# Splitting the S5 output stage in two, loading one stage ahead, and a two-level chunk scan, in an eight-core encoder layer on Trainium2

## What was changed

Tables of stage 0 are stored by ACT instead of SP, W as soon as it is made. The first x tile is loaded in stage 0. w_in comes in three DMAs (k and v, q, u). The `Us` stores get one semaphore for each quarter. The first attention pair and the mask are loaded in stage A, into the top of SBUF, where the buffers of own tiles lie that are free by then. VD, VDT, Xs, the masks and mD come in stage B. Wl comes in two halves. At the end of C1 POOL copies the powers A^1 to A^15 into VD and A^16 into A512. The scan is two-level, in place in `G2`: 15 steps on 8 runs of 16 chunks at once, 7 steps between the runs, then the entering state's part added in each run. The outputs are split: the Toeplitz part of all groups runs beside the scan, and goes to `yall`; the states are copied to Xs (5 copies on DVE, 3 on ACT), and the state part follows (even groups, then odd ones, 6 banks) and is added by DVE. ACT takes the eviction of YT and, raw, of T0; POOL masks T0. y goes out by one DMA of 2 KB rows per group, in another layout, and stage E reads it in pieces of 256 bytes.

```diff
         def sp_0(e):
...
-            sp_c0_store(e)
+            e.dma_start(out=xt[0][:], in_=xext.ap()[0:TA, :].rearrange("(st p) d -> p st d", p=128)).then_inc(s_xt[0], 16)
...
-        def sp_c0_store(e):
+        def act_c0_store(e):
             e.wait_ge(s_a32, 9)
             e.dma_start(out=P8_s.ap(), in_=P8[:].rearrange("p a q k -> p (a q k)")).then_inc(s_tab, 16)
+            e.wait_ge(s_wn, 2)
+            e.dma_start(out=W_s.ap()[:, 1:3].rearrange("p a q n -> p (a q n)"), in_=Wt[:].rearrange("p a q n -> p (a q n)")).then_inc(s_tab, 16)
...
         def sp_a(e):
...
+                if ti == NTA + 5:
+                    first_pair_free(e)
+                    kq_load(e, 0)
...
         def pool_a(e):
-            e.dma_start(out=win_b[:], in_=w_in.ap().rearrange("(kc p) n -> p kc n", p=128)).then_inc(s_win, 16)
+            for cs_ in (slice(512, 1536), slice(0, 512), slice(1536, 2048)):
...
+                if ti == NTA + 1:
+                    first_pair_free(e)
+                    e.dma_start(out=maskT[:], in_=consts.ap()[:, 640:1152]).then_inc(s_mask, 16)
+                    v_load(e, 0)
...
                     for cc in range(4):
+                        if is_own[ti]:
+                            e.wait_ge(s_ua, 28 + cc + 1)
+                        else:
+                            e.wait_ge(s_uv, 32 * (segof[ti] - 1) + 28 + cc + 1)
                         for gl in range(8):
                             e.dma_start(out=Us.ap()[segof[ti], cc * 8 + gl].rearrange("(s c) n -> c s n", c=16),
-                                        in_=ud[gl * 16:(gl + 1) * 16, cc, :, :]).then_inc(s_us, 16)
+                                        in_=ud[gl * 16:(gl + 1) * 16, cc, :, :]).then_inc(s_us[cc], 16)
...
         def sp_b(e):
...
+                if p == 1:
+                    c1_tables(e)
...
         def pool_b(e):
-            e.dma_start(out=maskT[:], in_=consts.ap()[:, 640:1152]).then_inc(s_mask, 16)
-            for p in range(4):
+            e.dma_start(out=mD[:], in_=consts.ap()[:, 1280:1344]).then_inc(s_mD, 16)
+            for p in range(1, 4):
...
         def sp_c1(e):
...
+                    for q4 in range(4):
+                        for dr in range(2):
+                            qs = slice(16 * dr + 4 * q4, 16 * dr + 4 * q4 + 4)
+                            e.dma_start(out=Wl[:, :, qs, :], in_=W_s.ap()[:, :, qs, :]).then_inc(s_wl[q4 // 2], 16)
...
         def dve_c2(e):
...
-            for st in range(127):
...
+            for i in range(1, 16):
...
+                c_dv.up(e.tensor_tensor(out=hP[:], in0=prev, in1=are, op=ALU.mult))
+                c_dv.up(e.tensor_tensor(out=hQ[:], in0=swap, in1=aim, op=ALU.mult))
                 own()
+                c_dv.up(e.tensor_tensor(out=hP[:], in0=hP[:], in1=hQ[:], op=ALU.add))
                 own()
+                c_dv.up(e.tensor_tensor(out=cur, in0=hP[:], in1=cur, op=ALU.add))
+            e.wait_ge(s_pa, 4)
+            for r in range(7):
...
+            for r in range(8):
+                for i0, n in ((0, 8), (8, 7)):
...
+                    c_dv.up(e.tensor_tensor(out=hP[:, 0:n, :, :], in0=first, in1=pre, op=ALU.mult))
+                    c_dv.up(e.tensor_tensor(out=hQ[:, 0:n, :, :], in0=swap, in1=pim, op=ALU.mult))
+                    own()
+                    c_dv.up(e.tensor_tensor(out=hP[:, 0:n, :, :], in0=hP[:, 0:n, :, :], in1=g, op=ALU.add))
+                    own()
+                    c_dv.up(e.tensor_tensor(out=g[:, :, 0, :], in0=hP[:, 0:n, 0, :], in1=hQ[:, 0:n, 0, :], op=ALU.subtract))
+                    last = e.tensor_tensor(out=g[:, :, 1, :], in0=hP[:, 0:n, 1, :], in1=hQ[:, 0:n, 1, :], op=ALU.add)
...
             e.wait_ge(s_hend, 1)
+            e.wait_ge(s_tg, 96)
...
         def pool_c3(e):
...
+                    e.wait_ge(s_t0r, h + 1)
...
+                    e.tensor_tensor(out=T0[h % 2][:], in0=T0r[h % 2][:], in1=maskfb[:], op=ALU.mult).then_inc(s_t0, 1)
...
+        def pe_c3_state(e, i, g):
...
+            e.wait_ge(s_hs[j2], 4)
+            yp = h_ps_c[i % 6]
...
+                    k = e.matmul(out=yp[:, m * 128:(m + 1) * 128], lhsT=lhsT, rhs=Xs[:, j2, q, :], start=(dr == 0),
+                                 stop=(dr == 1), skip_group_check=True)
...
         def dve_c3(e):
...
+            for i, g in enumerate(H_ORDER):
+                e.wait_ge(s_ph, i + 1)
+                e.wait_ge(s_ysb, g + 1)
+                e.tensor_tensor(out=yall[:, g, :].rearrange("p (n m) -> p n m", m=4),
+                                in0=h_ps_c[i % 6][:].rearrange("p (m n) -> p n m", m=4),
+                                in1=yall[:, g, :].rearrange("p (n m) -> p n m", m=4), op=ALU.add).then_inc(s_yfin, 1)
...
         def pool_e_small(e, t):
...
-            e.dma_start(out=yt[:], in_=y_s.ap()[:, t, :].rearrange("(c p) n -> p c n", p=128)).then_inc(s_sm, 16)
+            for c in range(4):
+                e.dma_start(out=yt[:, c, :].rearrange("p (s n) -> p s n", s=8), in_=y_s.ap()[c * 128:(c + 1) * 128, :, t * 64:(t + 1) * 64]).then_inc(s_sm, 16)
```

More of the change, by code:

```diff
@@ L227, in act_0 @@
             act_c0(e)
+            act_c0_store(e)
         def dve_0(e):
@@ L487, in build @@
         oth_u0 = [4 * sum(is_oth[:ti]) for ti in range(NTILE + 1)]
-        s_win = sem("s_win")
+        s_win = [sem(f"s_win{i}") for i in range(2)]
         s_tval = sem("s_tval")
@@ L512, in build @@
         s_vst = [sem(f"s_vst{i}") for i in range(2)]
-        s_us = sem("s_us")
+        s_us = [sem(f"s_us{i}") for i in range(4)]
         s_uo = sem("s_uo")
@@ L553, in build, with first_pair_free @@
             sw_ps = [ps(f"sw_ps{i}", [128, 512], F32, pa) for i in range(2)]
+        px.close()
+        def first_pair_free(e):
+            e.wait_ge(s_qk, unit0[NTA])
+            e.wait_ge(s_uost[0], 64)
+            e.wait_ge(s_uost[1], 64)
+            e.wait_ge(s_qst[0], 64)
+            e.wait_ge(s_qst[1], 64)
+            for i in range(2):
+                e.wait_ge(s_kst[i], 16 * (NTA // 2))
+                e.wait_ge(s_vst[i], 64 * (NTA // 2))
         def sp_a(e):
@@ L611, in pool_a @@
                 e.wait_ge(s_uost[b], 64)
-            e.wait_ge(s_us, n_u)
+            for cc in range(4):
+                e.wait_ge(s_us[cc], 4 * 128)
         def fcs_at(ti, j):
@@ L855, in build, with at_top @@
         s_ao = [sem(f"s_ao{i}") for i in range(2)]
-        with ExitStack() as pb:
[L857 to L862, removed]
+        top = [229344]
+        def at_top(name, shape):
+            n = 2
+            for k in shape[1:]:
+                n *= k
+            top[0] = (top[0] - n) // 32 * 32
+            return nc.alloc_sbuf_tensor_at(name, list(shape), BF16, offset=top[0])
+        maskT = at_top("maskT", [128, 512])
+        kT = [at_top("kT0", [128, EXT])]
+        qT = [at_top("qT0", [128, SEG])]
+        vd1 = [at_top("vd1_0", [128, 33, 1, 130])]
+        vd4 = [at_top("vd4_0", [128, 9, 4, 130])]
+        vd16 = [at_top("vd16_0", [128, 3, 16, 130])]
+        pcpre = ExitStack()
+        VD = sb("VD", [128, 2, 2, 32, 9], F32, pcpre)
+        VDT = sb("VDT", [128, 2, 2, 32, 9], F32, pcpre)
+        Xs = sb("Xs", [128, 2, 32, 128], BF16, pcpre)
+        mD = sb("mD", [128, 64], BF16, pcpre)
+        maskfb = sb("maskfb", [128, 2, 128], F32, pcpre)
+        flc = sb("flc", [128, 6], F32, pcpre)
+        with ExitStack() as pb:
+            kT.append(sb("kT1", [128, EXT], BF16, pb))
+            qT.append(sb("qT1", [128, SEG], BF16, pb))
+            vd1.append(sb("vd1_1", [128, 33, 1, 130], BF16, pb))
+            vd4.append(sb("vd4_1", [128, 9, 4, 130], BF16, pb))
+            vd16.append(sb("vd16_1", [128, 3, 16, 130], BF16, pb))
             pT = [sb(f"pT{i}", [128, 2, 512], BF16, pb) for i in range(3)]
@@ L893, in sp_b @@
                 if p == 0:
-                    for i in range(2):
-                        e.dma_start(out=kT[i][:], in_=kT_s.ap()[i * 128:(i + 1) * 128, :]).then_inc(s_kq[i], 16)
-                        e.dma_start(out=qT[i][:], in_=qT_s.ap()[i * 128:(i + 1) * 128, :]).then_inc(s_kq[i], 16)
+                    kq_load(e, 1)
                 for u in range(4):
@@ L929, in pool_b @@
                     e.wait_ge(s_pvB, NG * (p - 1))
[L930 to L936, removed]
+                v_load(e, p)
         def pe_b(e):
@@ L1055, in build @@
         s_ys = sem("s_ys")
-        s_wl = sem("s_wl")
+        s_wl = [sem(f"s_wl{i}") for i in range(2)]
         s_uc = [sem(f"s_uc{i}") for i in range(3)]
-        s_uown = sem("s_uown")
+        s_uown = [sem(f"s_uown{i}") for i in range(2)]
         s_D = sem("s_D")
@@ L1065, in build @@
         s_hend = sem("s_hs")
-        s_hs = sem("s_hsc")
+        s_pa = sem("s_pa")
+        s_hs = [sem(f"s_hsc{i}") for i in range(2)]
         s_DT = sem("s_DT")
@@ L1343, in pe_c3_out @@
                 e.wait_ge(s_ysb, g - 1)
-            first = True
+            u = U_own[g // 2 % 2]
             for dr in range(2):
```

285 lines of the change are left out of this document (162 added, 123 removed).

## The computation

```
h = RMSNorm(x) * (1 + scale1) + shift1;  [q | k | v | u] = h @ W_in      (2048 columns)
attn = 8 heads x 64, dilated centred windows (128,1) (512,4) (2048,16), merged by their denominators
ssm  = per direction and group: state h_t = A h_(t-1) + B u_t (64 complex states, 32 groups x 16
       channels), y = Re(C h), both directions added, + D u;  gelu, GLU
x = x + gate1 * ([RMSNorm(attn) | RMSNorm(ssm)] @ W_o)
x = x + gate2 * SwiGLU(h2);  y = RMSNorm(x)
```

## Baseline

| | |
|---|---|
| median of 3 runs | 3163.27 us (3161.97 to 3164.04) |
| profiled execution | 3184.67 us, span 3183.0 us (core 7, the slowest; the others 3155.3 to 3177.2) |
| busy, share of the span | PE 74%, DVE 52%, ACT 33%, POOL 13% |
| granted TensorE clock, mean | 0.882 to 0.884 |
| stages, from the span's start | A from 226.1, B 988.4, C1 1353.4, scan and outputs 1492.2, E 1845 |

### One profiled run, no edit

How to read it: one execution, slowest core, us unless ns; L and a number is a source line. 1 busy time by engine, 2 the same in 40 slices (tenths; PEclk the granted TensorE clock), 3 DMA queues, 4 the chain that set the end, 5 groups by cost and what they waited for, 6 DMA issues and landing times.

```text
span 3183.0 us, 42736 instructions; the slowest of 8 cores (3155.3 to 3183.0 us)
## 1 busy us (share of the span) xinstructions
PE 2368.0 (74%) x13404; PEld 1287.6 (40%) x13404; DVE 1649.5 (52%) x3461; ACT 1046.6 (33%) x1503; POOL 425.9 (13%) x542
## 2 busy tenths in 40 slices
PE   6943899976781979836006606999999999999996
PEld 6941344433440545412004403444444444444443
DVE  4942666655660656628772224645555455546432
ACT  2004455545651766624012211322222131313110
POOL 1800121402204220035003210000000000000000
PEclk9999899988995887968558857999999999999998
DMA  5567567886627993185003386526363535344140
GB/s 136 152 216 189 112 153 147 173 180 210 222 98 214 115 175 101 35 243 175 0 1 47 51 160 149 143 84 175 101 151 105 140 114 132 129 117 140 60 145 34
DMA packets 245080, 415.53 MB, mean 131 GB/s; under 512 B 115840, under 2 KB 138784, under 8 KB 240768
## 3 DMA queue, kind: packets, MB, share of 16 engines
q1 hardware_dynamic: 149984, 271.06, 29.6%
q0 software_dynamic: 84480, 140.69, 22.5%
q10 hardware_dynamic: 10400, 1.05, 0.3%
HBM read 354.31 MB, written 94.27 MB: 141 GB/s over the span
## 4 chain that ended last, share of the span: by engine, by line
PE 49%; DVE 14%; DMA 12%; issue 10%; SPq 7%; POOL 3%; ACT 3%; ACTq 1%; DVEq 1%; POOLq 0%
PE ps_h L1640 16%; PE ps_mm L1664 10%; PE pj_ps L655 9%; SPq L1291 5%; DMA xt<-xext 3%; DMA w<-w3b 2%; PE ps_acc L969 2%; DMA xt<-xoth 2%; PE ps_mm L1615 2%; PE ps_mm L1617 2%; PE pj_ps L652 2%; PE ps_s L952 2%; POOL Us L603 2%; PE tp_ps L625 1%; PE ps_ss L1602 1%
## 5 line engine op out<-in xcount | busy, mean ns | idle before, releaser
L1640 PE MATMUL ps_h<-h2T,w 128*128 128x512 bf16 x2816 | 647.2, 388 | 25.5 <-DMA w<-w3b 13.9
L655 PE MATMUL pj_ps<-hT,win_b 128*128 128x512 bf16 x1664 | 400.6, 387 | 46.5 <-DVE hT L759 27.1
L1640 PEld LDWEIGHTS ps_h<-h2T,w 128*128 128x128 bf16 x2816 | 279.7, 101 | 368.4 <-issue 67.1
L1664 PE MATMUL ps_mm<-actT,w_b 128*128 128x512 bf16 x1408 | 305.2, 379 | 0.0
L1734 ACT ACTIVATE silu<-ps_h 128x512 f32<-128x512 f32 x176 | 103.5, 592 | 443.8 <-PE ps_h L1640 443.8
L655 PEld LDWEIGHTS pj_ps<-hT,win_b 128*128 128x128 bf16 x1664 | 158.1, 99 | 218.5 <-issue 64.6
L1907 DVE TENSOR_TENSOR actT<-ps_h,silu 128x512 bf16<-128x512 f32 x176 | 121.0, 689 | 230.2 <-PE ps_h L1640 214.8
L683 ACT ACTIVATE sqj<-xt 128x1024 bf16<-128x1024 f32 x144 | 151.1, 1049 | 252.0 <-DMA xt<-xext 225.9
L985 ACT ACTIVATE pT<-ps_s 128x1024 bf16<-128x1024 f32 x192 | 194.6, 1023 | 113.2 <-PE ps_s L952 108.5
L969 PE MATMUL ps_acc<-pTm,vd 128*65 128x128 bf16 (+1 forms) x1280 | 169.6, 295 | 56.0 <-DMA vd<-v_s 33.9
L625 PE MATMUL tp_ps<-ident_b,xn 128*128 128x128 bf16 x1152 | 101.7, 225 | 143.0 <-DVE xn L753 57.6
(11 more groups left out here) (210 smaller groups left out, 3321.0 us busy)
## 6 DMA issues: line engine op xcount, KB each, us to landing
xt<-xoth SPq DMA_DIRECT2D x24, 2048.0 KB, 8.3
w<-w1b SPq DMA_DIRECT2D x176, 256.0 KB, 2.9
w<-w3b SPq DMA_DIRECT2D x176, 256.0 KB, 3.3
wada<-w_ada SPq DMA_DIRECT2D x16, 1536.0 KB, 8.0
xt<-xext SPq DMA_DIRECT2D x12, 2048.0 KB, 19.1
Us<-ud POOLq DMA_DIRECT2D x128, 128.0 KB, 8.1
Uc<-Us SPq DMA_DIRECT2D x64, 256.0 KB, 4.1
xT<-xTown POOLq DMA_DIRECT2D x8, 2048.0 KB, 13.0
```

The costliest lines, as they stand in the source:

```text
L655: i = e.matmul(out=pj_ps[n % 4][:], lhsT=win_b[:, kc, col0:col0 + 128], rhs=hT[b][:, kc, :], start=(kc == 0), stop=(kc == 7))
L1640: i = e.matmul(out=h_ps[n % 4][:], lhsT=w13[k % 3][:, wi, kc, :], rhs=h2T[:, kc, :], start=(kc == 0), stop=(kc == 7))
L1664: i = e.matmul(out=bank[:], lhsT=w2_b[:, j, dc * 128:(dc + 1) * 128], rhs=actT[:, j, :], start=(j == 0), stop=(j == NFC - 1))
```

## Forecast, written ahead of the run

Five barriers cut the kernel, so time is a sum over stages, several losing time to waits rather than TensorE's work. Terms -18 -10 -36 +15 -19 -27 -136 +10 = -221 take the 3163.3 us median to 2942, range 2885 to 2992.

## Measured

Faster: a run takes 6.7% less time than it did.

The changed kernel takes 0.933 of the time of the kernel before (95% interval 0.928 to 0.938): 2950 us by that ratio, against 3162.6 in the runs beside it, so 212 us less. In later runs it was 0.931 (0.928 to 0.934). 2942 was forecast, with a range of 2885 to 2992. The profiled execution is 221.2 us shorter than the one of before (spans of 2961.8 and 3183.0). In some executions of either kernel the cores of one die are granted a lower clock and the time is some per cent longer (3186 and 3168 us for the changed kernel); ratios are taken over the others.

A forecast was written before the change was run, and what follows sets the result against it.

The forecast's parts named there:

- Start of A, -10: Stage A's start: first x already loaded and w_in in three pieces let tile 2 start sooner, saving 10 us.
- Us stores, -36: Stage A: a semaphore per quarter shortens DVE's waits for Us stores, 31 us, plus 5 at the stage's end.
- First pair in A, +15: Stage A: loading the first attention pair there delays x loads, costing 15 us.
- B, -19: Stage B: start wait for vd goes, but pair 2's v, landing 19 us sooner, still makes PE wait some 30.
- C1, -27: Stage C1: tables already loaded and Wl halved start PE's third run at +25 instead of +51, saving 27 us.
- The scan: Chunk scan: two levels take 99 us instead of 144.6; beside a 130 us loop, GpSimd delays DVE 60, ending at 176.
- After the scan: Outputs: copies 9 us, additions 25 with stores at that pace, 7 to finish; C1's end to E falls 136.
- Stage E, +10: Stage E: reading y in 256-byte pieces instead of 512 costs 10 us, later tiles hiding it.
- (a): Rival for the scan stage: no lock, DVE and GpSimd interleave; stage 43 us shorter, 2899 us; chance 0.13.
- (b): Rival for A, B and C1: loads ahead only move waits; 2995 us; chance 0.14.
- (c): Rival for E: y's short pieces slow the w1 and w3 stream, making the kernel slower, 3219 us; chance 0.03.
- (d): Rival for the scan: strided operands cost double, 99 us more, 3041 us; chance 0.04.

The follow-up runs named there:

- experiment 10: Changed kernel with Us stores and evictions waiting for all quarters again: 0.936 of the kernel before, about 16 us slower than the changed kernel.
- run 8: Not a follow-up run: in "By the third run 8 MB", the run is TensorE's third run of matmuls in C1, and 8 MB is the loads forecast by then.
- experiment 9: Changed kernel with the first attention pair's loads and mask back at the start of stage B: 0.932 of the kernel before.
- experiment 6: Changed kernel with C1's loads reordered, Wl's second half and Ys behind the third Uc: 0.931 of the kernel before.
- experiment 2: Changed kernel with DVE's carry and scan begun only after the Toeplitz loop: 0.943 of the kernel before, about 37 us slower than the changed kernel.
- experiment 1: Changed kernel with the two-level scan undone to 127 steps, overlap with the loop kept: 0.946 of the kernel before.
- experiment 3: Changed kernel without 60 of 64 GpSimd DT products and all T0 masking: 0.918 of the kernel before, about 40 us faster than the changed kernel.
- experiment 5: Changed kernel with y and its tile as bf16, halving the stored bytes: 0.924 of the kernel before, about 21 us faster than the changed kernel.

## Review

### Why the prediction was right, and where it was not

The forecast was 2942 and the ratio gives 2950: a fall of 212 us for 221. That the profiled execution shows 221.2 is luck in part, since it compares two single cores (the mean of the eight fell by 233.3), and since errors of single steps cancelled. By its own steps, on the profiled cores where nothing else is said:

- **Stage 0 to A, -18:** -16.6. The barrier is at 209.5, and Yb's store, issued at 199.4, sets it.
- **Start of A, -10:** about -20. I took the third tile's x to stand behind all 13 MB; it was used 37 us after the barrier, not 47.
- **Us stores, -36:** -27 (experiment 10). The stall left is 14 us, where 9.5 was forecast.
- **First pair in A, +15:** +14.6 (experiment 9) in A, with ACT waiting 14.8 us for x at 679.66. The three terms add up to -32; A is 24.0 shorter on the profiled core and 33 on the mean of the eight (762.7 to 729.8).
- **B, -19:** -31, and -26.5 on the mean. v of the third pair is late next, as forecast, but it lands 28 us sooner than before, not 19: 177.7 us for the 56,576 pieces that are left by the prediction's count are 3.1 ns each, not 3.3. It costs 16.9 us there, not 30; other cores waited up to 31.
- **C1, -27:** -10.5, and -13.4 on the mean: the term that missed most. Two steps of it failed. By the third run 8 MB were to have come at 0.3 MB/us; about 10 MB had (269 GB/s over 37.4 us), since Ys, issued right behind the second Uc (1305 to 1310, 14.3 us to landing), comes in beside it. So the run starts at +37, not +25. And where it does start at +24.5, in experiment 6, the stage is 1 to 3 us shorter, for a later run waits for Uc in its place: "the stage goes on at 2.6 us a run" after the third run is not so.
- **The scan.** 99 us for two levels alone: 99.9 (experiment 2), which is 44.7 less than the 144.6 of before, for a forecast of 45; beside the loop it is 44.9 (experiment 1). Carry of 17: 16.3. The loop, 130: 96 beside the scan and 78 alone. Alone, ACT is busy 2.3 us a group, where I had 2.9, and the waits that made 3.8 of it aren't there. GpSimd's delay of DVE, 60: 41 (experiment 3), or 44 with all else that the loop does to DVE. DVE's end, 176: 160.
- **After the scan.** Copies 9 (9.3), additions 25 (19), last store and barrier 7: 27. I let 8 MB be stored "at the same pace" as the additions; writing takes 41 us. So the stage ended as forecast (+216 for +217), 16 us won by the scan and 6 by the additions, 20 lost by the stores: a right sum from two wrong terms. The last addition ended at +189, where +210 was to show it.
- **Stage E, +10:** -2.8. DVE's first operation waits 28.5 us where it waited 32.4, for rdt, which stands behind y in the queue. y's short pieces don't show in E's time, not even at 128 bytes. The Trainium skill's page "DMA: Bandwidth & Descriptors", section "Specifications", asks for 512 bytes or more for full rate. The loads of y behind the first tile's agree in sign, by little (half the bytes in as many pieces landed in 8.9 us, all of them in 8.4), and E hides them.

Of the rivals, (a) had no lock: level one's 0.95 to 1.1 us beside GpSimd and 0.69 without it (experiment 3) exclude it. (b) holds in one part, B's wait, and its x waits over 30 us in total between 660 and 750 didn't come (16.2). (c) didn't happen: PE's waits for w3 in E are 11.1 us in total, where they were 13.9. Nor did (d): experiment 2 gives the strided operations 0.69 us.

**GpSimd beside DVE.** Alone, GpSimd's work in the loop is 72.5 us (experiment 2), near the 70 of the forecast, and it cost DVE 41.4 (experiment 3): 0.57 of it, or 0.61 with the 2.5 us of all else. The four ctm of before gave 0.62, my lower value of 44, and I moved away from it towards the whole. The single operations swelled to 1.1 to 1.3 us, not to 1.4. The Trainium skill's page "SBUF — State Buffer", section "SBUF: two separate sides", has the two kinds of operation shut each other out for a whole instruction. By that rule alone the delay would be the 72.5; the trace agrees that each lengthens the other's operations (DT 1.02 us instead of 0.8), but not by the whole. GpSimd's 72.5 us and some 42 us of DVE's (98.1 busy for carry and scan alone, less the 56.1 behind the loop), 114 in all, went through in 96 us, so in part they ran at once. What part of an instruction shuts the other out, no run here shows.

### What to carry to other kernels

Before you hide a serial chain behind another engine's loop, measure that engine's price on the chain's own operations: here a loop of 78 us was hidden for 44 us of slower operations, and a share of 0.62, near the 0.57 to 0.61 measured, could be read from six instructions of the kernel before. Then ask what bounds the stage once the chain is shorter; a tail of stores that no engine shows as busy was worth 20 us and was found by its GB/s, not by its queue. Before you reorder loads, ask what waits once the first of them is early: in C1 the wait only moved to a later load. A load behind long conversions on one queue may be worth moving between them: here three DMAs issued earlier gave 30 us, and the whole first pair loaded a stage ahead 7.

### What I had not expected of the hardware

- Stores from SBUF to DRAM ran at 204 GB/s on one queue and on two, with the DMA engines shown busy for only 0.53 of the time, while C1's loads ran at 262 GB/s at 0.98. Half the bytes took 22 us instead of 40 (experiment 5), so a DMA share of about one half seems to have been a full one.
- The span of a queue's issues (1.24 us each) looked like the price of issuing, and was the transfers' pace: with half the bytes it fell to 0.69.
- Taking a wait of 17 to 31 us out of B gave 32 to 33 us, with the granted clock at 0.90 instead of 0.84 over the stage.
- GpSimd's and DVE's operations lengthened each other, yet 114 us of their work went through in 96.
